# Hybrid decoder step on eight cores: the scan's state product in three rounded passes, and the sample's state in a shared room

**Trace summary.** The page is one execution under the profiler, slowest core; times in us unless marked ns, Lnnn a source line. Parts: engine busy times, 40 slices in busy tenths (PEclk is TensorE's granted clock), DMA queues, the critical chain, the costliest instruction groups (busy, mean ns, idle before and its releaser), DMA issues. The chain is left out here.

```text
span 1099.9 us, 20688 instructions; the slowest of 8 cores (1090.1 to 1099.9 us)
## 1 busy us (share of the span) xinstructions
PE 1048.1 (95%) x8399; PEld 859.6 (78%) x8399; DVE 665.2 (60%) x1079; ACT 586.2 (53%) x1224; POOL 189.5 (17%) x225
## 2 busy tenths in 40 slices
PE   8899999999999999999999989999999899889988
PEld 7798877997779977899766768887777777667776
DVE  6498346994468944779548822222343656776674
ACT  7255577345783456834579512132415636667773
POOL 0100123101232012320133200000001315540000
PEclk9999999999999999999999999999999999899999
DMA  8212131430314315334064632136123128656012
GB/s 248 96 39 71 31 80 39 143 90 23 100 44 122 110 25 87 57 95 99 18 166 141 215 100 67 58 134 221 38 93 153 41 86 269 241 201 242 4 53 91
DMA packets 59656, 116.30 MB, mean 106 GB/s; under 512 B 21314, under 2 KB 43450, under 8 KB 55466
## 3 DMA queue, kind: packets, MB, share of 16 engines
q1 hardware_dynamic: 59562, 114.98, 34.9%
HBM read 102.13 MB, written 12.83 MB: 105 GB/s over the span
## 5 line engine op out<-in xcount | busy, mean ns | idle before, releaser
L2435 PE MATMUL bank<-uH,wxh 128*128 128x344 f32 x536 | 178.0, 332 | 7.0 <-ACT raw L1904 4.1
L2437 PE MATMUL bank<-uH,wxl 128*128 128x344 f32 x536 | 173.2, 323 | 0.0
L2436 PE MATMUL bank<-uL,wxh 128*128 128x344 f32 x536 | 173.1, 323 | 0.0
L2435 PEld LDWEIGHTS bank<-uH,wxh 128*128 128x128 f32 x536 | 102.5, 191 | 9.9 <-ACT raw L1904 5.3
L2436 PEld LDWEIGHTS bank<-uL,wxh 128*128 128x128 f32 x536 | 102.4, 191 | 1.4 <-issue 1.4
L2437 PEld LDWEIGHTS bank<-uH,wxl 128*128 128x128 f32 x536 | 102.4, 191 | 0.0
L2167 DVE SCALAR_TENSOR_TENSOR xbc<-raw,cw,xbc 128x1035 f32<-128x1035 f32 x72 | 93.5, 1298 | 2.6
L1826 POOL TENSOR_TENSOR xdtd<-xdt,dend 128x512 f32<-128x512 f32 (+1 forms) x36 | 37.8, 1050 | 262.2 <-DVE xdt L2196 224.4
L626 PE MATMUL bank<-wh,yh 128*128 128x512 f32 (+1 forms) x192 | 76.3, 397 | 3.7 <-DVE yl L652 3.3
L1981 ACT ACTIVATE mix<-mix,pac 128x128 f32<-128x128 f32 (+2 forms) x288 | 77.7, 360 | 1.6 <-DMA mix<-scratch_acum 1.6
L628 PE MATMUL bank<-wh,yl 128*128 128x512 f32 (+1 forms) x192 | 75.6, 394 | 0.0
(11 more groups left out here) (379 smaller groups left out, 2365.6 us busy)
## 6 DMA issues: line engine op xcount, KB each, us to landing
wr<-in_wblk SPq DMA_DIRECT2D x21, 2048.0 KB, 10.0
wx<-in_win SPq DMA_DIRECT2D x24, 512.0 KB, 5.7
mix<-scratch_acum SPq DMA_DIRECT2D x20, 512.0 KB, 4.8
wz<-in_wz SPq DMA_DIRECT2D x4, 2048.0 KB, 12.5
scratch_yT<-yT SPq DMA_DIRECT2D x20, 256.0 KB, 5.4
yin<-scratch_yT SPq DMA_DIRECT2D x10, 512.0 KB, 4.1
h<-in_xr SPq DMA_DIRECT2D x5, 512.0 KB, 5.0
scratch_h<-h SPq DMA_DIRECT2D x5, 512.0 KB
```

What stands on the lines that cost most here:

```text
L2435: pe.matmul(to, wxh[:, n % 3, k, :], high, start=(k == 0), stop=False)
L2436: pe.matmul(to, wxh[:, n % 3, k, :], low, start=False, stop=False)
L2437: last = pe.matmul(to, wxl[:, n % 3, k, :], high, start=False, stop=(k == KT - 1))
```

**Old kernel.**

| | us |
|---|---|
| median of three runs (1105.42 to 1114.89) | 1110.97 |
| the profiled execution's own time | 1101.75 |
| its span on the slowest core | 1099.9 |
| TensorE busy (8399 matmuls) | 1048.1 (95%) |
| VectorE busy | 665.2 (60%) |
| ScalarE busy | 586.2 (53%) |
| GpSimd busy | 189.5 (17%) |

**Task.**

```python
def ssd(x, dt, A, B, C, h0, chunk):
    ...
    xdt = x * dt[..., None]
    cb = jnp.einsum('bclgn,bcsgn->bclsg', C, B)
    y_diag = jnp.einsum('bclsgr,bcsgrp->bclgrp', cb[..., None] * decay_ls, xdt)
    decay_end = jnp.exp(acum[:, :, -1:] - acum)
    states = jnp.einsum('bcsgn,bcsgrp->bcgrpn', B, xdt * decay_end[..., None])
    chunk_decay = jnp.exp(acum[:, :, -1])

    def step(h, inp):
        dec, st = inp
        return h * dec[..., None, None] + st, h
    ...
    y_off = jnp.einsum('bclgn,cbgrpn->bclgrp', C, h_in) * jnp.exp(acum)[..., None]
```

**Patch.** The state product becomes three passes that add up in PSUM: high by high, high by low, low by high. ScalarE's copy of B now rounds into `bth`; VectorE subtracts it from PSUM into `btl`, ahead of the masked product `cbm`. GpSimd makes `xdtd`, copies it rounded into `xdh`, and subtracts that into `xdl`, which lies in the room of `xdtd`; each of the first two is waited for before the next. `btl` lies in the room of `dta`. TensorE waits for `cbm` in place of `btok`. To make room for `xdh`, `hS` is placed in the third room of `zs`: its load also waits for the squares of the group before, and ScalarE's gate t = 2 waits until the group's `hS` is stored.

```diff
--- before.py
+++ after.py
@@ -255,21 +255,25 @@
         XDT0 = sb.at
         xdt = sb("xdt", [P, 2, GW])
         xdtd = sb("xdtd", [P, GW])
+        xdl = placed("xdl", sb.at - 4 * GW, [P, GW], FR)
 
         xpk = placed("xpk", sb.at, [P, XF, PACK])
         y = sb("y", [P, 2, GW])
         zs = sb("zs", [P, 3, GW])
+        hS = placed("hS", sb.at - 4 * GW, [P, GW])
         xp = sb("xp", [P, GW])
         yT = sb("yT", [P, 2, XF, P])
         hT = sb("hT", [P, GW])
-        hS = sb("hS", [P, GW])
+        xdh = sb("xdh", [P, GW], FR)
         nwg = sb("nwg", [P, GW])
-        btok = sb("btok", [P, 2, DS])
+        bth = sb("bth", [P, 2, DS], FR)
         cbm = sb("cbm", [P, 2, P])
         zlate = placed("zlate", sb.at, [P, 3, GW])
         uPH = sb("uPH", [P, KT, PACK], FR)
         uPL = sb("uPL", [P, KT, PACK], FR)
-        dtv, dta, ea, pac, dend, dec = (sb(n, [P, NU, NH]) for n in ("dtv", "dta", "ea", "pac", "dend", "dec"))
+        dta = sb("dta", [P, NU, NH])
+        btl = placed("btl", sb.at - 4 * NU * NH, [P, 2, DS], FR)
+        dtv, ea, pac, dend, dec = (sb(n, [P, NU, NH]) for n in ("dtv", "ea", "pac", "dend", "dec"))
         vec = sb("vec", [P, 3, NH])
         ybuf = sb("ybuf", [P, 4])
         rb = sb("rb", [P, TOK])
@@ -828,8 +832,7 @@
             eng.wait_ge(q["hS_stored"], 16 * NG)
             eng.wait_ge(q["tail_stored"], 16)
 
-        def rest_gpsimd(pool):
-            chain = Chain(pool, q["pchain"])
+        def rest_gpsimd(pool, chain):
             for n in range(T_AFTER + 3):
                 root(pool, n, TURNS[n][0])
             pool.wait_ge(q["piece_done"], 2 * NY)
@@ -1747,6 +1750,7 @@
                     load_columns(g * CF + 5)
 
                 need(sp, q["hS_stored"], 16 * g)
+                need(sp, q["ssy_ready"], NY * g)
                 sp.dma_start(hS[:, :], a["h0"][:, g * GW:(g + 1) * GW]).then_inc(q["h0_landed"], 16)
                 need(sp, q["yn_ready"], NY * g)
                 sp.dma_start(nwg[:, :], a["m_norm_w"][:, g * GW:(g + 1) * GW].broadcast_to([P, GW])).then_inc(q["nw_landed"], 16)
@@ -1795,6 +1799,7 @@
 
         @block.gpsimd
         def _(pool):
+            chain = Chain(pool, q["pchain"])
             pool.memset(ones[:, :], 1.0).then_inc(q["memset_done"], 1)
             pool.memset(raw[:, :, 0:CK - 1], 0.0).then_inc(q["memset_done"], 1)
             pool.memset(ms[:, :], 1.0).then_inc(q["memset_done"], 1)
@@ -1823,7 +1828,9 @@
                 r = rows(u)
                 pool.wait_ge(q["xdt_ready"], n + 1)
                 need(pool, q["st_full"], n)
-                pool.tensor_tensor(hv(xdtd[0:r, :]), hv(xdt[0:r, n % 2, :]), heads(dend[:, u, :], g, r), ALU.mult).then_inc(q["xdtd_ready"], 1)
+                chain(pool.tensor_tensor(hv(xdtd[0:r, :]), hv(xdt[0:r, n % 2, :]), heads(dend[:, u, :], g, r), ALU.mult))
+                chain(pool.tensor_copy(xdh[0:r, :], xdtd[0:r, :]))
+                pool.tensor_tensor(xdl[0:r, :], xdtd[0:r, :], xdh[0:r, :].bitcast(F32), ALU.subtract).then_inc(q["xdtd_ready"], 1)
 
             def inverse_root(m):
                 r = YR[m % NY]
@@ -1855,7 +1862,7 @@
                     if u == SPARSE + 1:
                         inverse_root(g * NY)
             inverse_root(NG * NY - 1)
-            rest_gpsimd(pool)
+            rest_gpsimd(pool, chain)
 
 
         @block.scalar
@@ -1912,6 +1919,8 @@
                     if g < NG - 1 or t < 3:
                         need(act, q["gated"], m - 2)
                         need(act, q["ssy_ready"], m - 2)
+                    if t == 2:
+                        act.wait_ge(q["hS_stored"], 16 * (g + 1))
                     act.wait_ge(q["item_full"], index[it] + 1)
 
                     if g == 0:
@@ -1970,7 +1979,7 @@
                 act.copy(xt[0:r, n % 3, :], bank[0:r, 2, :]).then_inc(q["xt_ready"], 1)
                 act.wait_ge(q["bc_full"], n + 1)
                 need(act, q["st_full"], n - 1)
-                act.copy(btok[0:r, n % 2, :], bank[0:r, 1, 0:DS]).then_inc(q["btok_ready"], 1)
+                act.copy(bth[0:r, n % 2, :], bank[0:r, 1, 0:DS]).then_inc(q["btok_ready"], 1)
 
             def decay(n):
                 g, u = divmod(n, NU)
@@ -2188,6 +2197,7 @@
                 r, w = rows(u), width(u)
 
                 dve.wait_ge(q["btok_ready"], n + 1)
+                dve.tensor_tensor(btl[0:r, n % 2, :], bank[0:r, 1, 0:DS], bth[0:r, n % 2, :].bitcast(F32), ALU.subtract)
                 causal = tri[0:r, 0:w] if not 0 < u <= SPARSE else tri[:, RES - 1:P:RES]
                 dve.tensor_tensor(cbm[0:r, n % 2, 0:w], bank[0:r, 1, DS:DS + w], causal, ALU.mult).then_inc(q["cbm_ready"], 1)
                 dve.wait_ge(q["xt_ready"], n + 1)
@@ -2495,13 +2505,15 @@
                                          xdt[0:r, n % 2, hh * HD:(hh + 1) * HD], start=True, stop=True)
                 last.then_inc(q["yd_full"], 1)
                 pe.wait_ge(q["xdtd_ready"], n + 1)
-                pe.wait_ge(q["btok_ready"], n + 1)
+                pe.wait_ge(q["cbm_ready"], n + 1)
                 if n:
 
                     pe.wait_ge(q["hS_ready"], g + (u > 0))
                     if u == 0:
                         pe.wait_ge(q["hT_ready"], 9 * g)
-                pe.matmul(bank[:, 7, :], btok[0:r, n % 2, :], xdtd[0:r, :], start=True, stop=True).then_inc(q["st_full"], 1)
+                pe.matmul(bank[:, 7, :], bth[0:r, n % 2, :], xdh[0:r, :], start=True, stop=False)
+                pe.matmul(bank[:, 7, :], bth[0:r, n % 2, :], xdl[0:r, :], start=False, stop=False)
+                pe.matmul(bank[:, 7, :], btl[0:r, n % 2, :], xdh[0:r, :], start=False, stop=True).then_inc(q["st_full"], 1)
 
             def turn_y(m):
                 r = YR[m % NY]
```

**Forecast.** The prediction took TensorE to bound the scan: 7 us saved by the cheaper product, 4 given back to GpSimd's chain and the shared room, so 3 to 4 us less: 1107.5 us, between 1099 and 1116.

**Outcome.** The edit cost 1.7% of the run time.

The changed kernel takes 1127.74 us (median of all 20 runs), the kernel before beside it 1113.32 us (20 runs). Some executions of every kernel show a lower granted clock on some cores and take longer, so each ratio leaves the longest out, each time "at full clock" is the median of the executions in which every core was granted 0.97 or more, and each stretch of the trace is the median over the cores granted 0.97 or more. The ratio is 1.0174, with a 95% interval of 1.013 to 1.0218: the change makes the kernel slower by 1.7%, some 19 us. At full clock the changed kernel takes 1120.4 us (9 executions), and the kernel before, timed beside the experiments, 1099.6 us (5 executions, beside the first four) and 1101.1 us (7, beside the last two).

What follows compares the result with a forecast made beforehand.

Steps and rivals of the forecast that it cites:

- TensorE sets the time: In the state space layer's scan, TensorE is busy 97.30 of 98.00 us, from 262 to 360 us.
- the product gets cheaper: State product as three rounded passes, not one float32 product: 0.2 us saved in each of 36 units, 7 us.
- the price of GpSimd's chain: Last group: GpSimd's 1.04 us becomes about 3.1; TensorE waits in about four units, 2 to 3 us in all.
- the first three groups free: Costs lie in the last group, whose units 0, 1, 3, 7 and 8 have no projection between them.
- The shared room: Last group's third gate waits for the state's store; if over 6 us, ScalarE and transposes stand 1 to 2 us.
- The strongest other side: Longer chain delays state fading and skip product, 1 us in some 20 tight units, plus slow store: 1124 us; chance 0.09.

Runs made afterwards that it cites:

- the first four: Changed kernel with last group's third gate in its own room 1.0155, one GpSimd operation 1.0022, both 0.9894; kernel before with the room alone 0.9959.
- the last two: Kernel before with only GpSimd's chain lengthened, ratio 1.0127; changed kernel with skip product and root moved ahead of the chain, ratio 1.0108.

**Why the prediction was wrong.**

It forecast 1107.5 us, within 1%, between 1099 and 1116; the change made the kernel 1.74% slower (1.3 to 2.2%), with a median of 1127.7 us. Times of "the scan" below are from the traces: its first three groups and its last group, from state product to state product, 475.6 us before and 494.4 after.

**The main cause is GpSimd's longer chain.** Making the high and low parts of x takes GpSimd three operations, each waiting for the one before: 3.0 to 4.3 us for a unit (core 3; median 3.4), in place of 1.04 us. With GpSimd back to one operation, all else as in the change, the ratio fell from 1.0174 to 1.0022 and the scan became 18 us shorter. With that chain alone put into the kernel before, the ratio was 1.0127 and the scan 16 us longer. The two agree, from either side.

**Where the change acts, TensorE sets the time, and the product gets cheaper: right, the saving too large.** The prediction took 0.2 us for each of 36 units, 7 us. The timeline shows 0.81 us from the product to the transposes behind it, where it was 0.96, so 0.15 us, 5 to 6 us if all of it were kept. With the chain and the last group's shared room both taken away the scan was only 2.3 us shorter: 3.0 us in the first three groups, and nothing in the last.

The Trainium skill says in "FP8 and Floating Point Precision", section "TensorE Precision Notes", that a true FP32 product is four passes through the array. The traces agree: 0.96 us for the one, 0.23 us from one rounded pass to the next.

**The failed step is the price of GpSimd's chain.** The prediction asked only whether TensorE would wait for the chain's own result: half a microsecond to one in some four units of the last group, 2 to 3 us. That wait was there, and of that size (3.5 us on one core, 2.9 on another). What the prediction left out of its sum is GpSimd's other readers, and they made the chain cost 16 to 18 us. In program order the skip product (the input times a per-head factor, added to the output rows) and, in unit 4, the inverse root for the norm of the first output tile stand behind the chain. VectorE waits for them, and what VectorE has after them, the addition to the state and the rows of the next turn, comes late as well. In the first group VectorE waited 2.76 us for that root where it had waited 0.51, and TensorE then 1.27 us for the state, where it had not waited; the same came back in the next two groups. At the end of each of the first three groups TensorE stood 1.91 us for the normed rows, and in unit 7 of the last group 5.4 us for the state (2.9 before; both on core 6). The prediction counted the first three groups free, since they have projections between the units. There the chain cost 9.8 us, that is what came back with one operation on GpSimd, and the groups were 6.9 us longer in the end. The 7 to 12 us from one unit's product to the next's don't cover a delay on an engine that passes it to another in program order.

That order is part of the cause was shown by moving the skip product and the root ahead of the chain: the first three groups went from 348.8 to 343.5 us (341.9 before), so 5.3 of the chain's 9.8 us there are its place. In the last group, where some units have no projection, the place didn't matter (145.8 us against 145.6).

**The shared room: the mechanism right, the size a little low, and a smaller cause.** The prediction gave 1 to 2 us if the store of the sample's state took over 6 us. It took 13.0 us; ScalarE stood 10.35 us for it and TensorE then 2.97 us. In the kernel before that store had taken 11.1 us, so its trace could have settled the condition. Giving the last group's third gate another room brought back 2.9 us in the change, and 3.0 us where GpSimd had one operation; with the room alone in the kernel before the last group took 2.7 us more, which is too little for the ratio to show (0.9959, from 0.99 to 1.0018).

**The strongest other side was named rightly, with too small a chance.** The prediction said that a longer chain delays the fading of the state and the skip product, on which VectorE and the next unit wait in order, and gave 1124 us. That the skip product comes late, in order, is what happened; the inverse root it did not name, and no run tells the fading apart. It had only 0.09 for slower by over 1%. That its number is near is in part luck: it priced 1 us in each of some 20 tight units, while the traces show two waits in each of the first three groups, which were held free, and a few in the last.

The terms as measured, each taken after the one before: 2.3 us saved by the passes with VectorE's subtraction, 3.0 us lost to the room, 18.1 us lost to the chain. Together that is the 18.8 us by which the scan is longer.

**What to carry to other kernels.**

Before work goes to an engine that is 17% busy, list everything that stands behind it in that engine's program order and who waits for each of those results; idle time of the engine as a whole is no room for it. If a reader is itself in order and feeds the engine that sets the time, the added time arrives there, even in units that look long enough. Short results that others wait for are better placed ahead of the new work: here that brought back 5.3 us. Where the units were short, in the last group, it brought nothing, and only taking the work off that engine helped.

**What the hardware showed.**

GpSimd's subtraction of two full tiles of 128 by 512 took 1.26 to 2.12 us (median 1.62, core 3), while the multiplication of the same size with a spread operand (one value for 64 columns) took 1.04 us and the rounding copy 0.61 us in the median. The prediction had 3.1 us for the chain, close to the shortest case (3.03 us; median 3.4).

VectorE's own operations got longer where they met GpSimd's. In the kernel before, the row norm at 182.69 (the last multiplication that makes the normed rows) ran with GpSimd idle; in the change it fell beside the skip product, and the product into xdt beside the subtraction (timelines of core 3):

```profile
182.69 0.74 DVE L2244 SCALAR_TENSOR_TENSOR y<-y,ybuf,nwg 128x512 f32<-128x512 f32 x1
```

```profile
185.67 1.30 POOL L1833 TENSOR_TENSOR xdl<-xdtd,xdh 128x512 fp32r<-128x512 f32 x1
186.92 1.49 POOL L1861 TENSOR_TENSOR xt<-xt,vec 128x512 f32<-128x512 f32 x1
...
185.74 1.77 DVE L2206 TENSOR_TENSOR xdt<-xt,dtv 128x512 f32<-128x512 f32 x1
187.43 1.53 DVE L2254 SCALAR_TENSOR_TENSOR y<-y,ybuf,nwg 128x512 f32<-128x512 f32 x1
```

Over all 24 row norms the median went from 0.75 to 1.45 us; with GpSimd back to one operation it was 0.75 again. The Trainium skill, "SBUF — State Buffer", section "SBUF: two separate sides", says that VectorE and GpSimd share one pair of ports as an exclusive lock, which a VectorE operation with two SBUF inputs and a GpSimd operation that reads SBUF each hold for their whole length. The trace agrees as far as it goes: the norm took 0.74 us alone and 1.53 us beside GpSimd. Of the 9.8 us that the chain costs in the first three groups, 5.3 went with its place in the order; how much of the rest, and of the last group's loss, is this lock and how much the chain's own length was not separated.
